# A decoder layer on eight cores: every other FFN weight chunk is loaded by the scalar engine's queue

### Which function is being tuned?

```python
def swiglu_ffn(hn, w_gate, w_up, w_down):
    return (jax.nn.silu(hn @ w_gate) * (hn @ w_up)) @ w_down

    ...
        m = hybrid_mixer(hn, ...)
        x = x + rmsnorm(m, post_mix_norm[l])
        hn = rmsnorm(x, pre_ffn_norm[l])
        f = swiglu_ffn(hn, w_ffn_gate[l], w_ffn_up[l], w_ffn_down[l])
        x = x + rmsnorm(f, post_ffn_norm[l])
```

### Which lines change?

A list `by_scalar` takes every other FFN chunk whose slot comes free at or after the first use of an FFN chunk; the last chunk of all stays out. The sync engine skips these. ScalarE issues them, ahead of each group's Silu, in their order and each behind a wait for its slot.

```diff
+        FFN_TURN = freed["gu", 0][1]
+        feeding = [key for key in plan if key[0] in ("gu", "down") and before[key] is not None
+                   and before[key][0] is chunk_used and before[key][1] >= FFN_TURN]
+        by_scalar = feeding[:-1][::2]
...
         @block.sync
         def _(sp):
             for key in plan:
+                if key in by_scalar:
+                    continue
                 if before[key] is not None:
...
+            def load_until(turn):
+
+                while to_load and before[to_load[0]][1] <= turn:
+                    key = to_load.pop(0)
+                    act.wait_ge(*before[key])
+                    act.dma_start(chunk(*key), source[key[0]][key[1]][:, 0:CHUNK])\
+                        .then_inc(loaded[place[key][0]], 16)
+
+            to_load = list(by_scalar)
             for i in range(GROUPS):
+                if i + 1 < GROUPS:
+                    load_until(freed["gu", 8 * i + 11][1])
                 act.wait_ge(gu_turned, i + 1)
```

### What does the profiler show before the change?

How to read it: one execution, slowest core, us unless ns; L and a number is a source line. 1 busy time by engine, 2 the same in 40 slices (tenths; PEclk the granted TensorE clock), 3 DMA queues, 4 the chain that set the end, 5 groups by cost and what they waited for, 6 DMA issues and landing times.

```text
span 644.8 us, 6379 instructions; the slowest of 8 cores (640.7 to 644.8 us)
## 1 busy us (share of the span) xinstructions
PE 544.1 (84%) x2696; PEld 270.6 (42%) x2696; DVE 171.4 (27%) x290; ACT 169.4 (26%) x249; POOL 2.6 (0%) x13
## 2 busy tenths in 40 slices
PE   8999999999999999999999996666666666666665
PEld 7876666545695788633333321111111111111111
DVE  3896888443445622122100000000000000000002
ACT  3963987546427534211000000000000000000002
POOL 1000000000000000000000000000000000000000
PEclk9999999999999999999999999899999999999999
DMA  8999986799999999999999999999999999999993
GB/s 239 345 341 345 329 297 196 251 301 342 339 342 338 342 330 327 311 336 346 345 343 337 330 337 342 344 342 337 335 341 341 344 344 337 338 342 343 340 341 114
DMA packets 30013, 208.12 MB, mean 323 GB/s; under 512 B 3728, under 2 KB 3744, under 8 KB 5280
## 3 DMA queue, kind: packets, MB, share of 16 engines
q1 hardware_dynamic: 29408, 207.12, 95.3%
q10 hardware_dynamic: 576, 0.59, 0.3%
HBM read 207.17 MB, written 0.52 MB: 322 GB/s over the span
## 4 chain that ended last, share of the span: by engine, by line
PE 49%; DMA 45%; DVE 2%; ACT 2%; SPq 0%; issue 0%; DVEq 0%; ACTq 0%
DMA ring<-w_in_ffn 21%; DMA ring<-w_down 11%; DMA late<-w_in_ffn 10%; PE z_ps L735 6%; PE z_ps L445 5%; PE z_ps L447 5%; PE z_ps L446 5%; PE bank L509 4%; PE bank L613 4%; PE bank L445 3%; PE bank L735 3%; PE bank L447 3%; PE bank L446 3%; PE bank L602 3%; PE bank L488 2%; PE bank L533 2%
## 5 line engine op out<-in xcount | busy, mean ns | idle before, releaser
L735 PE MATMUL z_ps<-ring,own 128*64 128x512 f32 x400 | 96.0, 609 | 35.2 <-DMA ring<-w_in_ffn 34.9
L735 PEld LDWEIGHTS z_ps<-ring,own 128*64 128x64 f32 x400 | 26.0, 137 | 99.6 <-DMA ring<-w_in_ffn 54.6
L735 PE MATMUL z_ps<-late,own 128*64 128x512 f32 x200 | 47.4, 601 | 15.4 <-DMA late<-w_in_ffn 15.4
L1065 ACT ACTIVATE silu_sb<-z_ps 128x256 f32<-128x256 f32 x6 | 2.3, 384 | 175.5 <-PE z_ps L516 175.5
L613 PE MATMUL bank<-ring,h_sb 128*64 128x512 f32 x128 | 30.7, 602 | 15.0 <-DMA ring<-w_down 15.0
L613 PE MATMUL bank<-late,h_sb 128*64 128x512 f32 x136 | 32.3, 601 | 12.7 <-DMA late<-w_down 11.7
L1065 ACT ACTIVATE silu_sb<-bank 128x256 f32<-128x256 f32 x5 | 1.9, 384 | 150.6 <-PE bank L516 150.6
L445 PE MATMUL z_ps<-act,wx_hi 128*128 128x512 f32 x96 | 39.4, 411 | 0.5 <-DVE act L1097 0.5
L447 PE MATMUL z_ps<-act,wx_lo 128*128 128x512 f32 x96 | 37.5, 390 | 0.0
L446 PE MATMUL z_ps<-act,wx_hi 128*128 128x512 f32 x96 | 37.4, 390 | 0.0
L1441 DVE TENSOR_SCALAR q_sb<-z_ps,stat 128x512 f32<-128x512 f32 x10 | 7.5, 751 | 95.0 <-PE z_ps L735 95.0
(11 more groups left out here) (222 smaller groups left out, 800.6 us busy)
## 6 DMA issues: line engine op xcount, KB each, us to landing
ring<-w_in_ffn SPq DMA_DIRECT2D x56, 1024.0 KB, 33.2
late<-w_in_ffn SPq DMA_DIRECT2D x26, 1024.0 KB, 33.1
late<-w_down SPq DMA_DIRECT2D x17, 1024.0 KB, 34.5
ring<-w_down SPq DMA_DIRECT2D x16, 1024.0 KB, 33.7
ring<-w_out_rows SPq DMA_DIRECT2D x11, 1024.0 KB, 11.2
wide<-w_down SPq DMA_DIRECT2D x10, 1024.0 KB, 32.2
ring<-w_q SPq DMA_DIRECT2D x8, 1024.0 KB, 27.9
ring<-w_g SPq DMA_DIRECT2D x8, 1024.0 KB, 19.8
```

The lines of the kernel that those rows point to most:

```text
L735: mm = pe.matmul(ps[hp * OWN:(hp + 1) * OWN, :], lhs[:, kt, :], chunk("gu", 8 * i + n)[:, at:at + NC], start=first and kt == 0, stop=last ...
```

### What were the times without the change?

| | |
|---|---|
| time, median of 2 runs | 645.54 us (645.41 to 645.67) |
| profiled execution, its own time | 646.52 us |
| its span (slowest core, core 0) | 644.8 us |
| spans of the other cores | 640.7 to 642.9 us |
| PE / DVE / ACT busy | 544.1 / 171.4 / 169.4 us (84 / 27 / 26%) |
| DMA queue of the sync engine (q1) | 207.12 MB, 95.3% of 16 engines' span |
| DMA queue of the scalar engine (q10) | 0.59 MB, 0.3% |
| HBM read | 207.17 MB, 322 GB/s over the span |

### What happened to the run time?

Run time stayed within half a per cent, up by 0.47%.

| | before | after |
|---|---|---|
| the runs compared, same series | 645.4 to 646.0 us | 646.9 to 649.8 us |
| ratio of these | | 1.0047 (95% interval 1.0034 to 1.006) |
| median of all runs of the series | 667.0 us (15 runs) | 663.97 us (18 runs) |
| DMA queues, sync / scalar (before: core 0; after: core 1) | 207.12 / 0.59 MB | 150.50 / 57.21 MB |
| issue to landing, scalar queue's FFN chunks (core 1) | | 61.7 to 64.8 us |

The change costs 0.47%, 645.5 x 0.0047 = 3.0 us, so 648.6 us beside the 645.54 us of before.

What follows compares the result with a forecast made beforehand. The prediction took the load rate (DMA engines 99% busy) as the bound; between about 5 us more (queues served in turn) and 1.8 us (in order of issue) it took +3.5 us: 649 us, range 642.5 to 657.

Steps and rivals of the forecast that it cites:

- The base of the sum, 645.5 us, and the range around it: Whole kernel: the time before the change, to which +3.5 us was added for 649 us; range 642.5 to 657 us.
- DMA-bound, no gain and no loss in the middle: From mid-FFN: DMA engines 99% busy at 341 to 342 GB/s, bytes unchanged, so a second queue changes no time.
- The rival, 2% more rate from two queues: Over the FFN's 320 us: two queues keep engines fuller, rate up 2%, about 639 us; no separate chance given.
- The scalar queue starts empty and the sync queue with 11 chunks: In the FFN: served in turn, scalar chunks would land early and sync chunks, needed first, late.
- the 2.04 us that the forecast read for two unhindered issues: Sync engine: two unhindered issues together took 2.04 us, against 3.13 us each when held back by a full queue.
- The mixing of +5 us (a lead) and +1.8 us (none) into +3.5 us: FFN end: in turn leaves 22 chunks, about 5 us more; in order of issue 1.8 us; between them +3.5 us.
- In turn or in order of issue: FFN loads: engines serve both queues in turn, about 5 us more, or in order of issue, 1.8 us more.
- The 11.1 us of a 512 KB load: Scalar queue: 512 KB took 11.1 us, so it got no large share, a sign of service in order of issue.
- 1.8 us for one chunk more of work: FFN end, served in order of issue: the last two chunks land together, leaving TensorE one chunk more, 1.8 us.
- ScalarE's waits and issues delay nothing: In the FFN: ScalarE is nearly empty, 0.38 us in 40, so its waits and issues cost no time.

### Why was the prediction near for the change, and where its steps failed?

For the change itself the forecast was 3.5 us more, 649 us. Measured against the kernel before it is 3.0 us more (ratio 1.0047), 648.6 us; two further comparisons gave 1.0081 and 1.0054, 5.2 and 3.5 us. The median over all executions of the changed kernel, 663.97 us, lies outside the range of 642.5 to 657 us.

**Main cause.** Two full queues are served in turn, so chunks land in pairs, and at the end the last two land together while TensorE still has both to do. With the last 24 chunks left to the sync engine alone, the kernel took 1.0029 of the time before, where the changed kernel beside it took 1.0081: 3.4 us of its 5.2 us came from there. By the profiles of these two the last chunk begins 2.2 us earlier. On one core that had loaded the same 192.9 MB by 590 us in both kernels, the chunk before the last was waited for until 635.24 us instead of 632.81. A smaller part, about 1 us, is a lower rate of the loads.

**The base of the sum, 645.5 us, and the range around it: this step failed.** The sum took the time of two executions of the kernel before, and the range gave nothing to what varies from one execution to the next. In the same series the kernel before had a median of 667.0 us over 15 executions, 21 us more. The missing time lies ahead of the FFN. In the profiled execution of the changed kernel cores 4 and 5 had loaded 185.1 and 185.7 MB by 590 us, the other six 192.6 to 193.4 MB, and their spans were 667.5 and 666.6 us against 643.3 to 646.7. The rate in 40 slices of some 16 us, core 4 and then core 1:

```profile
GB/s 236 345 345 336 335 164 137 147 289 252 297 322 337 345 344 340 323 311 341 344 343 341 329 330 343 340 342 343 333 337 348 336 342 341 331 345 339 339 338 143
GB/s 251 341 342 339 342 274 196 282 300 338 341 342 345 345 329 323 304 333 340 339 340 338 334 339 332 335 342 342 338 340 341 340 338 336 336 345 342 340 327 106
```

From about 83 to 134 us core 4 loads at 137 to 164 GB/s. The kernel before took 666 to 686 us in 9 of its 15 executions too, so the change isn't the cause. What is stays open.

**"DMA-bound, no gain and no loss in the middle": held but for about 1 us.** From 470 to 510 and from 550 to 590 us the DMA engines were 99% busy in both kernels, at 341 to 342 GB/s before and 339 to 340 after. The small loss of rate, 0.4%, was not in the forecast. The rival, 2% more rate from two queues, shows in no profile (and the best slice of one queue was 346 GB/s, not the 345 that it was argued from). A second queue adds waiting chunks (61.7 to 64.8 us from issue to landing on the scalar queue, 32.1 to 34.5 us before) and no rate. The Trainium skill says the same in "DMA: Bandwidth & Descriptors", section "Issuing engines are not separate DMA queues": the issuing engines' queues feed the same 16 DMA engines. The trace agrees with 339 against 341 GB/s.

**"The scalar queue starts empty and the sync queue with 11 chunks": this step failed.** The figure of 11 chunks came from a time to landing of the whole FFN and an issue at 484 us. The scalar queue starts at 295.5 us. A sync chunk issued around then lands in 11.3 us, which at 3.07 us a chunk is about 4 in flight (an estimate), and the first two scalar chunks in 13.5 us, hardly earlier or later. An issue takes 0.33 us on both engines, which shows queues that aren't full; the 2.04 us that the forecast read for two unhindered issues holds the wait between them as well. From 300 to 370 us TensorE is busy throughout (70.00 us of 70), and chunks become due to load only as it uses them. So both queues filled side by side and neither got ahead. The mixing of +5 us (a lead) and +1.8 us (none) into +3.5 us came close to the measured sum by luck: there was no lead, and in its place stood a lower rate of the loads, about 1 us, and a part that wasn't settled.

**"In turn or in order of issue" was left open; it is in turn.** With the scalar queue started only after the sync queue was full, scalar chunks issued from 470 to 500 us landed after 14.9 us and sync chunks issued in the same stretch after 64.3 us, and the kernel lost 14.7 us. The 11.1 us of a 512 KB load, taken for evidence of order of issue, was misleading; why that load took so long isn't shown. The Trainium skill, "DMA: Bandwidth & Descriptors", section "Queues, rings and completion order", has each DMA engine go round the queues that have work, a packet at a time. That run agrees on the turns; it doesn't show how long one is.

**"1.8 us for one chunk more of work" was the right term, but not the whole of what the end cost.** In the profiles the two kernels of the main cause differ by 2.2 us in the start of the last chunk, or by 1.5 us without two cores that were already behind in loading, and the single core with equal bytes by 2.4 us. In the times it is 3.4 us. Part of the difference can be the clock. Working on two chunks and then idling 2 us or more, TensorE was granted 0.77 to 0.93 from 430 to 590 us on six cores, against 0.98 to 1.00 on the same chip before the change, where it worked on one chunk and idled about 1 us. Single chunks ran at the lower of its two levels, 1.2 GHz (eight matmuls in 3.68 us instead of 1.94). While the loads bind, that is free; after the last landing it isn't: the last chunk took 2.28 to 2.31 us instead of 1.89 on four cores of the chip with 1.0081. The two cores that ended last there ran it in 1.89 us, so for the time of that execution this isn't shown to count.

**"ScalarE's waits and issues delay nothing": wrong in the small, right for the end.** An issue into a full queue holds ScalarE, and Silu behind it. Core 1 of the changed kernel, timeline:

```profile
434.85 3.54 PE L620 MATMUL bank<-wide,h_sb 128*64 128x512 f32 x8 [4.58 <-DVE h_sb L1467]
...
455.57 11.52 ACTq L1072 DMA_DIRECT2D ring<-w_in_ffn  x2
456.82 0.66 PE L523 MATMUL bank<-ident,q_sb 128*128 128x128 f32 x4
467.18 0.39 ACT L1083 ACTIVATE silu_sb<-bank 128x256 f32<-128x256 f32 x1 [32.84 <-issue]
...
631.05 0.39 ACT L1083 ACTIVATE silu_sb<-z_ps 128x256 f32<-128x256 f32 x1 [22.51 <-PE z_ps L523]
```

Silu ran 9.7 us after its transposes had ended (457.5 to 467.18), and once TensorE waited 4.58 us for what follows from a late one. The DMA engines stayed 99 to 100% busy meanwhile, so it cost nothing, and the last Silu came at once: the scalar engine's last issue was over by 585 us.

**What stays open.** With the end repaired, 1.9 us are left (1.0029, at least 1.0017). The lower rate covers about 1 us of them: from 370 to 590 us the cores moved 340.2 and 340.4 GB/s on average in the two profiles with one queue, and 338.6 to 339.2 in five profiles with two, and by 590 us they had loaded 193.3 and 193.4 MB against 192.8 to 193.0 (cores that weren't held up ahead of the FFN). Why two queues move less wasn't tried. The rest, and why the same kernel lost 5.2 us in one comparison and 3.0 and 3.5 us in two others, wasn't settled; in the profile of the first the two cores that ended last had loaded 192.3 and 191.8 MB by 590 us.

### What carries over to other kernels?

Where the DMA engines are busy all the time, a second issuing queue brings no bytes; it mainly changes the order in which they land, and a consumer that takes chunks in order then has more to do after the last landing. If two queues are used, start both while neither is backed up, and let one alone carry the last chunks. Don't put issues that can meet a full queue in front of compute that others wait for: here Silu ran 9.7 us late, and it was free only because the loads were the bound. And run the kernel before more than twice ahead of giving a range: two executions of 645.4 and 645.7 us stood for a series with a median of 667.0 us.

### What was not expected of the hardware?

- Loading each 1 MB chunk as partitions 0 to 63 on one queue and 64 to 127 on the other lowered the rate from 340 to 272 GB/s, with the DMA engines as busy as before, 88 us in all. The Trainium skill, "DMA: Bandwidth & Descriptors", section "Rules for kernel authors", advises against two transfers to disjoint partition halves, as both spread over the same 16 engines; the advice holds here. What lowered the rate wasn't tried.
- Gaps of 2 to 3 us between pairs of chunks, in place of about 1 us between single ones, went with a granted clock of 0.77 to 0.93 instead of 0.98 to 1.00, though TensorE had the same work to do.
- On four cores of the kernel with the late start the granted clock was 0.81 from 300 to 370 us, with TensorE busy without a gap and before its second queue had begun. The other four cores of that execution, and all eight of the kernel before on another chip, had 1.00 in that stretch. The level differs between cores of one execution, not only with the work.
